# Whole fp32 weights for the key and value projections in the 2-chunk program of an eight-core encoder layer

**Profiler page.** How to read it: one execution, slowest core, us unless ns; L and a number is a source line. 1 busy time by engine, 2 the same in 40 slices (tenths; PEclk the granted TensorE clock), 3 DMA queues, 4 the chain that set the end, 5 groups by cost and what they waited for, 6 DMA issues and landing times.

```text
span 1019.7 us, 23467 instructions; the slowest of 8 cores (792.2 to 1019.7 us)
## 1 busy us (share of the span) xinstructions
PE 922.6 (90%) x10592; PEld 527.9 (52%) x10592; DVE 353.6 (35%) x726; ACT 219.6 (22%) x488; POOL 47.0 (5%) x104
## 2 busy tenths in 40 slices
PE   8899999999999999999999999989986787766784
PEld 7675558776777677776776444433321121211221
DVE  4576537654565556574743401110000000000001
ACT  5340103323343434342422311010000000000000
POOL 7530000000000000000000000000000000000000
PEclk9899999997999999999999999999999999997998
DMA  7667981111211111111329999999999999999971
GB/s 228 185 204 238 332 296 54 44 55 33 55 48 40 49 50 43 45 54 35 95 75 329 333 343 342 348 320 345 344 342 385 419 421 420 419 408 383 409 302 34
DMA packets 43756, 226.99 MB, mean 223 GB/s; under 512 B 5136, under 2 KB 6160, under 8 KB 20352
## 3 DMA queue, kind: packets, MB, share of 16 engines
q1 hardware_dynamic: 42368, 219.70, 60.5%
q0 software_dynamic: 1136, 5.68, 1.7%
q10 hardware_dynamic: 144, 0.03, 0.0%
HBM read 224.87 MB, written 0.52 MB: 221 GB/s over the span
## 4 chain that ended last, share of the span: by engine, by line
PE 67%; DMA 23%; DVE 3%; POOL 3%; issue 2%; ACT 1%; DVEq 0%; POOLq 0%; SPq 0%; ACTq 0%
PE ps L1290 10%; PE ps L1284 10%; DMA ring_b<-in_w_stream 10%; DMA ring_c<-in_w_stream 9%; PE ps L1286 8%; PE ps L1285 8%; PE ps L1674 6%; PE ps L1686 5%; DMA ring_a<-in_w_stream 5%; PE ps L1822 5%; PE ps L1546 2%; PE ps L1554 2%; PE ps L1343 1%; PE ps L1352 1%; PE ps L1334 1%
## 5 line engine op out<-in xcount | busy, mean ns | idle before, releaser
L1284 PE MATMUL ps<-act_hi,w_hi 128*128 128x512 f32 x336 | 150.4, 448 | 4.2 <-DVE w_lo L859 4.2
L1286 PE MATMUL ps<-act_hi,w_lo 128*128 128x512 f32 x336 | 134.1, 399 | 0.5 <-issue 0.5
L1285 PE MATMUL ps<-act_lo,w_hi 128*128 128x512 f32 x336 | 134.3, 400 | 0.0
L1271 DVE TENSOR_TENSOR relu_ff<-relu_ff 128x512 f32<-128x512 f32 x8 | 5.5, 692 | 274.3 <-ACT relu_ff L846 274.3
L622 ACT ACTIVATE w_hi<-w_raw 128x512 fp32r<-128x512 f32 (+1 forms) x104 | 63.2, 610 | 112.2 <-PE ps L1286 107.4
L859 DVE TENSOR_TENSOR w_lo<-w_raw,w_hi 128x512 fp32r<-128x512 f32 (+1 forms) x104 | 70.8, 684 | 29.9 <-ACT w_hi L622 29.7
L1284 PEld LDWEIGHTS ps<-act_hi,w_hi 128*128 128x128 f32 x336 | 64.0, 191 | 28.7 <-issue 7.6
L1286 PEld LDWEIGHTS ps<-act_hi,w_lo 128*128 128x128 f32 x336 | 64.5, 192 | 15.0
L1285 PEld LDWEIGHTS ps<-act_lo,w_hi 128*128 128x128 f32 x336 | 64.7, 193 | 8.5 <-issue 0.2
L1674 PE MATMUL ps<-ring_c,ff_turned 128*64 128x512 f32 x200 | 53.0, 664 | 16.6 <-DMA ring_c<-in_w_stream 15.2
L622 ACT ACTIVATE ff_turned<-ps 128x512 f32<-128x512 f32 x8 | 4.8, 597 | 275.7 <-PE ps L1294 275.7
(11 more groups left out here) (338 smaller groups left out, 1322.0 us busy)
## 6 DMA issues: line engine op xcount, KB each, us to landing
ring_b<-in_w_stream SPq DMA_DIRECT2D x70, 1024.0 KB, 26.8
ring_c<-in_w_stream SPq DMA_DIRECT2D x61, 1024.0 KB, 26.8
ring_a<-in_w_stream SPq DMA_DIRECT2D x49, 1024.0 KB, 12.7
w_raw<-in_w_split SPq DMA_DIRECT2D x96, 256.0 KB, 3.3
x_t<-in_x_turned SPq DMA_DIRECT2D x8, 512.0 KB, 7.3
ring_a<-in_mem_turned POOLq DMA_DIRECT2D x1, 2048.0 KB, 8.2
w_raw<-in_w_lora SPq DMA_DIRECT2D x8, 128.0 KB, 5.0
ring_a<-in_a_bias POOLq DMA_DIRECT2D x1, 1024.0 KB, 5.6
```

The lines of the kernel that those rows point to most:

```text
L1284: mm(dst, a_hi, b_hi, start=start, stop=False)
L1285: mm(dst, a_hi, b_lo, start=False, stop=False)
L1286: return mm(dst, a_lo, b_hi, start=False, stop=stop)
```

**Starting point.**

- time, median of 3 runs: 1016.37 us (1014.3 to 1022.27)
- the profiled execution: 1021.47 us
- span of its slowest core, core 4 (8 chunks): 1019.7 us
- core 0 (8 chunks): 1000.7 us
- cores 2 and 6 (6 chunks): 935.3 and 932.1 us
- cores 3 and 7 (4 chunks): 864.7 and 866.0 us
- cores 1 and 5 (2 chunks): 794.7 and 792.2 us
- core 4: PE, DVE, ACT busy: 922.6, 353.6, 219.6 us
- core 4: its chain that ended last: PE 67%, DMA 23%, DVE 3%

**Computes.**

```python
xn = rms_norm(h, norm_mix[l])
proj = xn @ w_in[l]                       # queries, keys, values of A, B and C
y_a = chunk_band_attention(...)           # own chunk and 8 before it
y_b = rwkv7_time_mix(...)                 # a state carried from chunk to chunk
y_c = sliding_sink_attention(...)
h = h + concat([y_a, y_b, y_c]) @ w_out[l]
h = h + CrossAttn(rms_norm(h), rms_norm(mem))
h = h + square(relu(rms_norm(h) @ mlp_w1[l])) @ mlp_w2[l]
return rms_norm(h, norm_final)
```

**Modification.** Only the program for 2 chunks (`TOKENS_FIRST`) changes in what it executes. There the normalized activations are kept as one fp32 copy (`act_whole`, 8 KB in each partition, the size of one ring slot), weights are loaded into 8 buffers of `split_space`, nothing is split, and each step is one fp32 product instead of three of rounded parts. Seven of the eight `ring_b` slots hold no activations any more; their seven stream units are issued in the midst of the projection units, without a wait. Then come the last two projection units, five units for `ring_c`, and one for the last slot of `ring_b`.

```diff
+    if early:
+        joins[K_C] = [slot_b + i for i in range(1, RING_B)] + [slot_c + 1 + i for i in range(5)] + [slot_b]
+        del joins[K_B]
...
+K_EARLY_C = K_C + RING_B - 1
+K_EARLY_B = K_EARLY_C + 5
...
+        act_whole = alloc(lay_x)("act_whole", [P, KT, P])
...
+            WHOLE = 2 * RAW
+            w_whole = split_space[:, 0:WHOLE * UNIT_W].rearrange("p (a b) -> p a b", a=WHOLE)
...
                 def split_unit(n):
+                    u, i = divmod(n, 3)
+                    src = w_lora[u] if split_is_lora(n) else w_split_in[2 * u + i - 1 if n < N_PAIR else n - UNITS]
+                    if TOKENS_FIRST:
+                        if n >= WHOLE:
+                            sp.wait_ge(s["w_used"], n - WHOLE + 1)
+                        sp.dma_start(w_whole[:, n % WHOLE, 0:unit_width(n)], src).then_inc(w_landed[n // 2 % RAW], 16)
+                        return
...
+                    elif TOKENS_FIRST and K_C <= k < K_C1:
+                        if K_EARLY_C <= k < K_EARLY_B:
+                            sp.wait_ge(s["xT_ev"], PAIRS)
+                            sp.wait_ge(s["y_mm"], PAIRS - 1)
+                        elif k == K_EARLY_B:
+                            sp.wait_ge(s["w_used"], N_SPLIT)
...
-                for k in range(K_C, K_B):
-                    stream_unit(k)
+                    if TOKENS_FIRST and UNITS <= u < UNITS + K_EARLY_C - K_C:
+                        stream_unit(K_C + u - UNITS)
+                first = K_EARLY_C
+                if not TOKENS_FIRST:
+                    for k in range(K_C, K_B):
+                        stream_unit(k)
+                    first = K_B
                 for n in range(N_SPLIT - 2, N_SPLIT):
                     split_unit(n)
-                for k in range(K_B, K_ALL):
+                for k in range(first, K_ALL):
                     stream_unit(k)
...
                 def split_hi(n):
-                    if n >= N_SPLIT:
+                    if n >= N_SPLIT or TOKENS_FIRST:
                         return
...
-                        copy(act_hi[:, kt, :], x_t[:, kt, :], scale=gain[:, G_MIX, kt:kt + 1]).then_inc(s["norm_hi"], 1)
+                        if TOKENS_FIRST:
+                            copy(act_whole[:, kt, :], x_t[:, kt, :], scale=gain[:, G_MIX, kt:kt + 1]).then_inc(s["norm_lo"], 1)
+                        else:
+                            copy(act_hi[:, kt, :], x_t[:, kt, :], scale=gain[:, G_MIX, kt:kt + 1]).then_inc(s["norm_hi"], 1)
...
                 def split_lo(n):
-                    if n >= N_SPLIT:
+                    if n >= N_SPLIT or TOKENS_FIRST:
                         return
...
+                def whole(n):
+                    pe.wait_ge(w_landed[n // 2 % RAW], 32 * (n // WHOLE + 1))
+                    return w_whole[:, n % WHOLE, :]
...
                 def token_unit_step(q, u, kt):
                     n = N_PAIR + UNITS * q + u
-                    if kt % 2 == 0:
-                        pe.wait_ge(s["w_split"], n + 1)
+                    w = whole(n)
...
-                    last = split_mm(ps[:, tile_bank(q, 0), 0:2 * P], act_hi[:, kt, :], act_lo[:, kt, :],
-                                    w_hi[:, n % SPL, cols], w_lo[:, n % SPL, cols], kt == 0, kt == KT - 1)
+                    last = mm(ps[:, tile_bank(q, 0), 0:2 * P], act_whole[:, kt, :], w[:, cols], start=kt == 0, stop=kt == KT - 1)
```

More of the change, by code:

```diff
@@ L111, in own_after, with ring_slots @@
     return (4 + 2 * u, 5 + 2 * u)
-def ring_slots():
+def ring_slots(early):
     slot_a, slot_b, slot_c = 0, RING_A, RING_A + RING_B
@@ L135, in ring_slots @@
     return slots, before, nth
-RING_SLOT, RING_BEFORE, RING_NTH = ring_slots()
+LATE_RING, EARLY_RING = ring_slots(False), ring_slots(True)
+K_EARLY_C = K_C + RING_B - 1
+K_EARLY_B = K_EARLY_C + 5
 def mlp_order():
@@ L218, in hybrid_layer @@
         lay_w2.close()
-        sb("split_space", [P, (RAW + 2 * SPL) * UNIT_W])
+        split_space = sb("split_space", [P, (RAW + 2 * SPL) * UNIT_W])
+        lay_x = ExitStack()
+        act_whole = alloc(lay_x)("act_whole", [P, KT, P])
+        lay_x.close()
         lay_a = ExitStack()
@@ L328, in window_programs @@
             tok_raw = rms_row_all[:, SEQ - 2 * P:]
+            RING_SLOT, RING_BEFORE, RING_NTH = EARLY_RING if TOKENS_FIRST else LATE_RING
+            WHOLE = 2 * RAW
+            w_whole = split_space[:, 0:WHOLE * UNIT_W].rearrange("p (a b) -> p a b", a=WHOLE)
             rm, rms_row, lora = (v[:, 0:S] for v in (restart_all, rms_row_all, lora_all))
@@ L434, in split_unit @@
                 def split_unit(n):
+                    u, i = divmod(n, 3)
[5 more added lines that the diff above has]
+                        return
                     if n >= RAW:
                         sp.wait_ge(s["w_split"], n - RAW + 1)
-                    u, i = divmod(n, 3)
-                    src = w_lora[u] if split_is_lora(n) else w_split_in[2 * u + i - 1 if n < N_PAIR else n - UNITS]
                     sp.dma_start(w_raw[:, n % RAW, 0:unit_width(n)], src).then_inc(w_landed[n % RAW], 16)
@@ L863, in vector_program @@
                 for u in range(UNITS):
-                    for kt in (2 * u, 2 * u + 1):
+                    for kt in () if TOKENS_FIRST else (2 * u, 2 * u + 1):
                         dve.wait_ge(s["norm_hi"], kt + 1)
@@ L1302, in tensor_program @@
                     mm(ps[:, 7, 0:P], ones[:, :], ones[:, :], start=True, stop=True)
-                for u in range(UNITS):
+                def whole(n):
+                    pe.wait_ge(w_landed[n // 2 % RAW], 32 * (n // WHOLE + 1))
+                    return w_whole[:, n % WHOLE, :]
+                for u in range(UNITS) if TOKENS_FIRST else ():
+                    n = 3 * u
+                    w = whole(n)
+                    for kt in (2 * u, 2 * u + 1):
+                        pe.wait_ge(s["norm_lo"], kt + 1)
+                        last = mm(span(BANK_LORA), w[:, kt % 2 * P:(kt % 2 + 1) * P], act_whole[:, kt, :], start=kt == 0,
+                                  stop=kt == KT - 1)
+                    last.then_inc(s["w_used"], 1)
+                    for kt in (2 * u, 2 * u + 1):
+                        n += 1
+                        mm(bank(BANKS_AV[0]), act_whole[:, kt, :], whole(n), start=kt == 0,
+                           stop=kt == KT - 1).then_inc(s["w_used"], 1)
+                for u in () if TOKENS_FIRST else range(UNITS):
                     n = 3 * u
```

**Outcome.** New time over old: 1.0227, so slower.

| | before | after |
|---|---|---|
| median | 1017.14 us (4 executions) | 1046.75 us (4 executions, 1039.35 to 1061.74) |
| ratio | | 1.0227, interval 1.0157 to 1.0297 |
| profiled execution | 1021.47 us | 1043.47 us |
| core 4 and core 0 (8 chunks) | 1019.7 and 1000.7 us | 1041.7 and 995.8 us |
| core 5 and core 1 (2 chunks) | 792.2 and 794.7 us | 726.2 and 732.9 us |

The ratio leaves out executions over 1.5% above the fastest of the same kernel, and those where the cores of one die ran over 1% longer at a lower clock; of the four after, two are used (1043.47 and 1039.35 us).

The account below looks back on a forecast made before the run. Core 4, limited by its DMA, was taken to set the time at 1019.7 us. Core 5 ending 17 + 7 = 24 us earlier, times 0.18, gave core 4 4 us; the forecast was 1012 us, range 1006 to 1018.

Parts of the forecast that it names:

- Only core 4's neighbour effect can reach the time: Core 4, code unchanged, sets the time at 1019.7 us; only what it gets from its neighbour's change can count.
- each microsecond that core 5 ends earlier gives it 0.18: Core 4, DMA-limited from about 755 us, gains (420 - 346)/420, or 0.18 us, per microsecond core 5 ends earlier.
- Core 5 ends 24 us earlier: Core 5's end, set by the stream: 17 us from seven early units plus 7 us from dropped splitting work.
- The seven early units: Core 5's stream: seven 1 MB units go out while its DMA is mostly idle, worth 17 us at 420 GB/s.
- The projection: Core 5: low parts on VectorE cost 20 us, 7 counted as gain; a whole product costs TensorE about 0.54 us.
- So core 4 gains 4 us and the kernel ends at 1012: Core 4: 24 us of earlier neighbour end times 0.18 gives 4 us; the kernel is predicted at 1012 us.
- The strongest way to slower: Longer whole products, and early loads taking bandwidth from core 4's small weight loads: core 5 no earlier, about 1021 us.

Follow-up runs that it names:

- the changed one with 13 operations more: Changed kernel with 13 VectorE operations behind the last result of cores 1 and 5, to end their program at about 845 us; median 1015.9 us of four.

**Why the prediction was wrong.**

The prediction was 1012 us in a range of 1006 to 1018; the measured median was 1046.75 us against 1017.14 us before. Main cause of the measured slowdown: on core 4, whose code did not change, one of the 16 shares of each weight load was served late, in two bursts after the neighbour's program had ended at 726.2 us. At the last unit it was 40.3 us behind the median share (1027.6 against 987.3 us), where it had been 18.1 us behind in the kernel before. The last share landed 22.4 us later than before, and the span of core 4 is 22.0 us longer. The kernels with the 2-chunk cores kept running, where no share was late, give an estimate of what the lag cost in all: core 4 ended at 992.0 us there with the change and at 1005.8 us without it, so about 50 of its 1041.7 us after and 14 of its 1019.7 us before. Core 0, with the same program, had a lag of 14.0 us at its last unit and ended at 995.8 us, earlier than before (1000.7 us).

- *Only core 4's neighbour effect can reach the time.* Right: the program of cores 0 and 4 has the same instructions, and core 4 set the time in the profile before and in that after. In the repeats it was core 4 or core 0, never another.
- *Core 4 streams at 346 GB/s beside core 5 and at 420 alone, so each microsecond that core 5 ends earlier gives it 0.18.* Right as far as the bandwidth goes. After the change core 4 moved 407 GB/s from 700 to 750 us. The Trainium skill states in "HBM Reference" (Specifications) that the two cores of a domain share its bandwidth, about 358 GB/s each when both stream and about 425 alone; the trace agrees, with 346 and 420. With the 2-chunk cores kept running to the end in both kernels, so that no share was late, cores 4 and 0 ended 13.8 and 13.4 us earlier with the change than without it in the profiled executions, and 10.6 and 9.7 us on average; 0.18 x 66 is 12.
- *Core 5 ends 24 us earlier.* Right way, wrong size: it was 66 us. The seven early units were sized well (17 us). The projection was not: I took 7 us for all that the splitting costs, and the five loads behind the projections went out 47 us earlier. A whole product costs TensorE more, not the same: 0.63 us from one to the next instruction (202.42 to 203.05 us) against the 0.54 us of a split step. What came back is the waiting for the split parts, and the granted clock of core 5, which rose from 0.77 and 0.74 to 1.00 in the two stretches from 150 to 250 us. How much of the 47 us each gives was not taken apart. Against it stands a new wait of 20.44 us for a projection unit issued at 123.19 us, right behind the early stream units.
- *So core 4 gains 4 us and the kernel ends at 1012.* This is the step that failed. It counted the neighbour's early end as a gain in bandwidth alone. In eight cases of the traces one share of the stream fell behind after the neighbour's program had ended, 63 to 114 us after in seven and 234 us in one. With the neighbours kept busy on VectorE after their last result, no share was over 2.6 us late, and the changed kernel took 995.71 us instead of 1019.42 us on the same chip (medians). An earlier end makes the exposed time longer by 66 us, and on core 4 a second burst fell into it. The profile before had the sign of it, and I passed over it: cores 0 and 4 run the same instructions, and core 4 took 19.0 us longer, with one ring load of 41.08 us in its chain where core 0 has one of 26.73 us (start, duration, what):

```profile
906.86 41.08 DMA ring_b<-in_w_stream
...
901.21 26.73 DMA ring_b<-in_w_stream
```

- *The strongest way to slower: longer whole products and early loads that harm core 4's small ones.* Not what happened. Core 5 ended earlier, and core 0 beside the same change did too. Whole products did take longer (0.63 against 0.54 us), and one projection unit did come late, but this cost core 5 less than it gained.

How steady is the slowdown? Not at all. The changed kernel was run three times: ratios of 1.0227 (1.0157 to 1.0297), 0.993 (0.9849 to 1.0011) and 0.987 (0.9791 to 0.995). The medians of all executions were 1046.75 against 1017.14 us, 1019.42 against 1022.63 us and 1029.61 against 1024.04 us. All three medians of the changed kernel lie above the forecast range, but how far above, and whether the kernel looks slower or not, was luck of the draw. The change has two opposite effects: a steady gain of about 10 to 14 us, and a longer exposure to a lag. With no trace of each execution, the distance between cores 0 and 4, which run the same program, stands for the lag: from 3.7 us up to 67.6 us (986.8 and 1054.4 us) in the ten executions of the second run. With the 2-chunk cores kept running it was 0.6 to 11.5 us in eight of nine executions. Which effect is greater depends on the executions drawn. A kernel before whose neighbours left out one MLP chunk and ended at about 755 us took 0.9946 (0.9885 to 1.0008) of the time: an earlier end alone isn't slower each time either. In some of the longest executions the granted clock of all four cores of a die was low as well, 0.78 to 0.84 in one of 1071.83 us; those are not put down to the lag.

What stays open is which traffic or state slows the one share after a neighbour's end, and whether the end of the program counts or the silence of its engines. No run showed it. From 996 to 1020 us the packets of the late share on core 4 took 580 ns instead of 313, and all other cores had ended by 995.8 us, each by its own start (core 4's rate rises from 346 to 423 GB/s between 705 and 715 us, just where core 5 stops loading by its own count, so the starts lie close). That speaks against contention with another core's stream. Nor was it tried whether the lag is there when no profile is taken: every execution here lists the spans of its cores.

**What to carry to other kernels.**

Where several cores run the same program, compare them with each other before predicting: a difference of 19 us between two such cores is no property of the code, and it can outweigh the change. A core that ends early gives its neighbour bandwidth, 346 to 420 GB/s here, but here it also exposed the neighbour to a late DMA share; judge such a change by the spans of all cores over many executions. When a load takes long while the DMA share is near one sixteenth, look at the last of its landings and not at the bandwidth.

**What the runs showed of the hardware that was not expected.**

- One of the 16 shares of a core's loads can fall behind for tens of microseconds: 572 ns for an 8192-byte packet instead of 313. It came in bursts: on core 4 of the changed kernel from 792 to 840 and from 950 to 1026 us, with the lag steady at 14 to 15 us in between. The others then run ahead only as far as the free ring slots go, and wait.
- The first unit over 5 us late came 63 to 114 us after the end of the neighbour's program in seven cases and 234 us in one. In no trace did one come while the neighbour's program was still running, though it had stopped streaming.
- Which of cores 0 and 4 was the later one went with the chip and not with the code. On one chip core 0 was later in 17 of 19 executions of the kernel before, in seven of ten of the changed one, and in all ten with one MLP chunk left out of the 2-chunk program. On another chip core 4 was later in all seven, six and four executions of the kernel before, the changed one, and the changed one with 13 operations more. With the 2-chunk cores kept running nearly to the end, on the first of these chips, core 0 was later in four of nine.
- A core whose projection no longer waits for split weights was granted a clock of 1.00 (2.4 GHz) instead of 0.74, a mixture of the two levels, with TensorE busy for 44.65 against 44.05 us of 50 (from 200 to 250 us). What raised the clock was not taken apart.
